# Feed-forward weights cast to bf16 in DRAM during the prefix, and loaded as bf16 in the attention

## The diff under test

Three DRAM tensors in bf16 are added. In prefix steps 4 to 13 GpSimd issues two DRAM-to-DRAM casts a step, 20 in all: 16 pieces of w_gate and w_up (two rows of chunks each), then four of w_down. In the attention the loads come from the bf16 tensors, behind a wait for all 20.

```diff
+    wgb_d = nc.dram_tensor("wgb", [2, 128, KC * DFF // 2], BF16).ap()
+    wub_d = nc.dram_tensor("wub", [2, 128, KC * DFF // 2], BF16).ap()
+    wdb_d = nc.dram_tensor("wdb", [2, 128, FH * D], BF16).ap()
...
+            pieces = []
+            for n in range(4):
+                src, dst = (w_gate_d, wgb_d) if n % 2 == 0 else (w_up_d, wub_d)
+                pieces += [(dst[n // 2][:, k * half:(k + 2) * half], src[n // 2][:, k * half:(k + 2) * half])
+                           for k in range(0, KC, 2)]
+            for hf in range(2):
+                pieces += [(wdb_d[hf][:, c0:c1], w_down_d[hf][:, c0:c1]) for c0, c1 in ((0, 6 * D), (6 * D, FH * D))]
+
+            def precast(t):
+
+                for dst, src in pieces[2 * (t - 4):2 * (t - 3)]:
+                    e.dma_start(out=dst, in_=src).then_inc(c_pre, 16)
...
                 if t == 5:
                     xg_tile(1)
+                if 4 <= t < 14:
+                    precast(t)
...
             e.wait_ge(h1s[2], 32)
+            e.wait_ge(c_pre, 320)
             for i in range(NMT):
 
                 n, q = i // 2, 4 * (i % 2)
-                dst, src = (wgH, w_gate_d)[0:2] if n % 2 == 0 else (wuH, w_up_d)
+                dst, src = (wgH, wgb_d) if n % 2 == 0 else (wuH, wub_d)
...
                 if i == NMT - 1:
                     e.wait_ge(a_mm, upos[("V", NMT - 1, 0)] + 1)
-                    e.dma_start(out=flat(wd[:, 0:FH, :]), in_=w_down_d[0]).then_inc(f_w[4], 16)
+                    e.dma_start(out=flat(wd[:, 0:FH, :]), in_=wdb_d[0]).then_inc(f_w[4], 16)
                     e.wait_ge(a_mm, len(units))
-                    e.dma_start(out=flat(wd[:, FH:FC, :]), in_=w_down_d[1]).then_inc(f_w[5], 16)
+                    e.dma_start(out=flat(wd[:, FH:FC, :]), in_=wdb_d[1]).then_inc(f_w[5], 16)
```

More of the change, by code:

```diff
@@ L265, in build_program @@
         f_pm = sem("f_pm")
-        a_rc, a_pm = sem("a_rc"), sem("a_pm")
+        a_rc, a_pm, c_pre = sem("a_rc"), sem("a_pm"), sem("c_pre")
         f_w = [sem(f"f_w{i}") for i in range(6)]
```

## What the kernel has to compute

```python
def reference(...):
    y = token_mixer(rms_norm(h, n_pre_mix), ...)          # gMLP group and RG-LRU group, one output projection
    h = h + rms_norm(y, n_post_mix)
    y = mem_cross_attention(rms_norm(h, n_pre_x), rms_norm(mem, n_mem), w_q, w_kv, w_o)
    h = h + rms_norm(y, n_post_x)
    y = swiglu(rms_norm(h, n_pre_ffn), w_gate, w_up, w_down)
    h = h + rms_norm(y, n_post_ffn)
    return h

def swiglu(h, w_gate, w_up, w_down):
    return (jax.nn.silu(h @ w_gate) * (h @ w_up)) @ w_down
```

## Where the time went without the edit

| what | value |
|---|---|
| median time | 1322.26 us |
| the profiled execution's own time, slowest core (core 7) | 1321.0 us, the span of the profile |
| spans of the cores | 1314.1 to 1321.0 us |
| TensorE busy | 1155.7 us, 87% |
| VectorE, ScalarE, GpSimd busy | 741.2, 737.6, 89.6 us |
| TensorE 180:420 | 57.82, 53.70, 55.37, 56.16 us busy in each 60 us |
| DMA share 180:420, by 60 us | 0.69, 0.32, 0.59, 0.30 |
| TensorE 872:884 and 884:900, granted clock | 0.80 and 1.00 |
| DMA w_down, issue to landing | 35.7 and 46.0 us |
| DMA w_gate pieces, issue to landing | 7.9, 18.1, 22.5 us (least, median, most) |
| wait of the first down unit on cores 0, 3, 5 | 4.8, 4.9, 5.0 us |

### Its profile

How to read it: one execution, slowest core, us unless ns; L and a number is a source line. 1 busy time by engine, 2 the same in 40 slices (tenths; PEclk the granted TensorE clock), 3 DMA queues, 4 the chain that set the end, 5 groups by cost and what they waited for, 6 DMA issues and landing times.

```text
span 1321.0 us, 22393 instructions; the slowest of 8 cores (1314.1 to 1321.0 us)
## 1 busy us (share of the span) xinstructions
PE 1155.7 (87%) x8529; PEld 827.4 (63%) x8529; DVE 741.2 (56%) x991; ACT 737.6 (56%) x1069; POOL 89.6 (7%) x129
## 2 busy tenths in 40 slices
PE   3677799989989787768799997989999999999996
PEld 1232344444444334457678786868888888888885
DVE  2789888988999877686565654213131321323131
ACT  3766678877878656786567675323323342323322
POOL 1001011111121210000000101000000000000000
PEclk9779889999999998889899998989999999999998
DMA  9455557425550512279669797941010101101000
GB/s 283 112 100 132 109 99 126 80 49 119 105 96 1 96 32 49 32 143 161 128 115 174 117 175 117 166 82 65 1 65 1 65 9 57 48 18 65 1 33 33
DMA packets 18505, 114.29 MB, mean 87 GB/s; under 512 B 2272, under 2 KB 2656, under 8 KB 11616
## 3 DMA queue, kind: packets, MB, share of 16 engines
q0 software_dynamic: 10944, 62.66, 30.4%
q1 hardware_dynamic: 7456, 50.19, 11.7%
HBM read 133.56 MB, written 33.55 MB: 127 GB/s over the span
## 4 chain that ended last, share of the span: by engine, by line
PE 54%; ACT 17%; DVE 13%; issue 11%; DMA 4%; POOL 1%; ACTq 0%; DVEq 0%; SPq 0%; POOLq 0%
ACT mem L987 15%; PE pmem L961 12%; PE pmem L946 10%; PE pmem L943 10%; PE pmem L585 6%; DVE mem L1389 5%; DVE mem L1381 4%; DMA mem<-w_down 3%; PE pmem L579 3%; PE pmem L696 3%; PE pmem L855 2%; ACT L987 2%; DVE mem L1466 2%; PE pmem L546 1%; DVE mem L1385 1%
## 5 line engine op out<-in xcount | busy, mean ns | idle before, releaser
L987 ACT ACTIVATE mem<-pmem 128x512 f32<-128x512 f32 (+7 forms) x258 | 186.0, 744 | 378.5 <-PE pmem L946 194.2
L1389 DVE SCALAR_TENSOR_TENSOR mem<-mem 128x512 f32<-128x512 f32 (+4 forms) x472 | 315.6, 736 | 144.4 <-ACT mem L987 137.4
L987 ACT ACTIVATE mem<-mem 128x512 f32<-128x512 f32 (+7 forms) x310 | 300.0, 1009 | 48.0 <-DVE mem L1389 22.7
L987 ACT ACTIVATE mem<-pmem,mem 128x256 f32<-128x256 f32 (+1 forms) x352 | 176.3, 578 | 92.4 <-PE pmem L606 41.1
L1381 DVE TENSOR_TENSOR mem<-mem,pmem 128x512 bf16<-128x512 f32 (+1 forms) x96 | 69.5, 730 | 242.4 <-ACT mem L987 242.0
L1381 DVE TENSOR_TENSOR mem<-mem 128x1024 f32<-128x1024 f32 (+3 forms) x85 | 140.3, 1667 | 84.6 <-ACT mem L987 83.0
L946 PE MATMUL pmem<-mem 128*128 128x256 bf16 x1408 | 182.5, 273 | 0.0
L943 PE MATMUL pmem<-mem 128*128 128x256 bf16 x1408 | 182.5, 273 | 0.0
L585 PE MATMUL pmem<-mem 128*128 128x512 bf16 x640 | 157.9, 404 | 18.1 <-DVE mem L1381 18.1
L961 PE MATMUL pmem<-mem 128*128 128x256 bf16 x1408 | 158.9, 275 | 6.4 <-DMA mem<-w_down 6.4
L961 PEld LDWEIGHTS pmem<-mem 128*128 128x128 bf16 x1408 | 138.9, 99 | 23.9 <-issue 6.6
(11 more groups left out here) (82 smaller groups left out, 796.1 us busy)
## 6 DMA issues: line engine op xcount, KB each, us to landing
h1d<-mem POOLq DMA_DIRECT2D x16, 1024.0 KB, 9.2
mem<-h1d SPq DMA_DIRECT2D x16, 1024.0 KB, 5.9
mem<-xs POOLq DMA_DIRECT2D x13, 1024.0 KB, 11.3
outp<-mem SPq DMA_DIRECT2D x16, 512.0 KB, 2.6
mem<-xs SPq DMA_DIRECT2D x6, 1024.0 KB, 20.6
mem<-w_uvg SPq DMA_DIRECT2D x3, 2048.0 KB, 13.3
mem<-w_gate POOLq DMA_DIRECT2D x8, 704.0 KB, 18.1
mem<-w_up POOLq DMA_DIRECT2D x8, 704.0 KB, 18.3
```

What stands on the lines that cost most here:

```text
L987: return e.activation(out=out, in_=in_, func=func, **kw)
L1389: return e.scalar_tensor_tensor(out=out, in0=a, scalar=s, in1=b, op0=op0, op1=op1)
```

## A guess before measuring

TensorE's wait for w_down after the attention was taken to lie on the path, with x tiles in the prefix at little risk: 1322 - 9 (wait and restart) + 2 (stalls) = 1315 us, range 1309 to 1322.

## On the chip

The kernel now needs 2.4% more time.

The kernel takes 1354.01 us (1353.1 to 1358.2, four runs), against 1322.26 us of the kernel before: ratio 1.024, 95% interval 1.0222 to 1.0257, so 2.4% slower. The profiled execution's slowest core is core 1, with 1351.4 us; on that core the kernel before took 1318.9 us.

What follows compares the result with a forecast made beforehand.

Steps and rivals of the forecast that it cites:

- The gain at w_down: First feed-forward tile: TensorE's 6.37 us wait for w_down's second half and 2.6 us of restarting vanish, about 9 us.
- The rate of the bf16 load: Attention's end: both w_down halves need an estimated 18 us at the non-casting queue's rate, instead of about 37 us.
- Most x tiles have some 30 us to spare: Prefix: most x tiles have that slack; the tightest, issued at 185.50, lands near 212 for statistics at 219.66.
- 2 us charged for stalls: Prefix: x tiles behind the added casts in GpSimd's queue cost 2 us in all.
- Size of the casts: Prefix: 17.3 MB of casts take about 110 us of all 16 engines, 9 us a gate/up step, 18 a down step.
- The way to the other side: Prefix: casts at half the assumed rate, four or five x tiles 3 to 4 us late, near 1328 us; slower 0.12.

## Looking back

### Why the prediction was wrong

The main cause: three pairs of casts stand ahead of x tiles in GpSimd's queue at the three places where another load stands just ahead too, the x tiles 5, 7 and 13 land 20, 21 and 29 us later, VectorE waits 50 us for them, and the prefix grows by 40.6 us on the core that is the slowest after the change, against a gain of 7.3 us in its feed-forward stage. With only those three pairs moved behind the last x tile, and the other 14 casts and all bf16 loads as in the change, the kernel took 1315.75 us instead of 1354.01. With all 20 casts in place but the attention loading from the float32 tensors again it took 1354.62, so the loss is not in the bf16 loads.

**The gain at w_down: right.** The forecast was that the 6.4 us wait of the first down unit and 2.6 us of slower matmuls behind it go, 9 us in all. The feed-forward stage fell from 496.4 us on the slowest core before to 487.2, by 9.2 us (by 7.3 in the mean of the eight cores). With only w_down cast ahead, one piece in each of the prefix steps 8 to 11, the kernel took 1314.48 us, 9 less than the 1323.5 of the kernel before.

**The rate of the bf16 load: right in kind, too high in size.** The forecast was 18 us for the two halves of w_down together, by the rate of the queue that casts nothing. On core 1 they were issued at 855.7 and 864.9 us and landed after 22.9 and 23.1 us, beside other transfers, so 32 us from the first issue to the last landing; before, the halves took 35.7 and 46.0 us on core 7. The last landing, at 888.0 us, is still 15 us ahead of the first down matmul.

**"Most x tiles have some 30 us to spare", and 2 us charged for stalls: this step failed.** The forecast took as the deadline of a tile the statistics matmul on TensorE (219.66 us for tile 7). But VectorE reads the tile first, to square it, and its program is in order: before the change it squared tile 7 at 207.37 us on core 7, 12 us ahead of the matmul. So the landing near 212 us that the forecast itself worked out for this tile was already 5 us too late.

```profile
207.37 2.29 DVE L1381 TENSOR_TENSOR mem<-mem 128x4096 bf16<-128x4096 bf16 x1
```

While VectorE waits for the tile, ScalarE waits for VectorE: 61.1 us in the prefix of core 1, against 22.0 before. Measured from landing to squares, no tile from 5 to 14 had more than 22.4 us to spare on core 1 of the kernel before, and the three that came late had:

| tile | issue to landing before | spare before | issue to landing after | later by | wait of VectorE after |
|---|---|---|---|---|---|
| 5 | 20.6 | none (it waited 0.26) | 41.0 | 20.4 | 20.6 |
| 7 | 20.1 | 1.8 | 40.7 | 20.6 | 19.0 |
| 13 | 10.7 | 18.3 | 39.2 | 28.5 | 10.3 |

In each row the wait is what is left of the delay once the spare time is used. Tile 5 the forecast did not look at. It took 20.6 us even before, while SyncE's queue was moving 2 MB of w_uvg (issued at 113.5 us) and copies from xs to h1d beside it. The backlog also reaches the tile behind a late one: tiles 6 and 8 landed 22 and 26 us later than before, more than their 14 and 18 us of spare time, and VectorE did not wait for them because the late tile ahead of each had already moved its squares back. Tiles 9 to 12 did have room with two pieces ahead of each. With only the three pairs moved no core waited for tile 6 or 8 either, and the slowest core issued its last x tile at 480.7 us (478.8 on the slowest core before). The change as made costs the prefix 40.6 us where the forecast had charged 2.

**Size of the casts: too small.** Taken were 9 us for a gate or up pair, by the mean rate of all casts into SBUF. A pair issued at 293.03 us, with the x tile before it landed and only the last us of a gMLP tile still under way, took 15.4 us for its second piece to land, and the median piece took 24 to 25 us. Tiles 5 and 7, right behind a gate or up pair, came 20 us later, where 9 had been charged. Tile 10, issued 13.5 us behind its pair, took 10.2 us, as little as before. For tile 13, the w_down pair had been put at 18 us and the delay was 28.5.

**The way to the other side.** It was named: casts slower than assumed, x tiles late, 1328 us. It had "four or five tiles late by 3 to 4 us each". In fact VectorE waited for three tiles, on core 1 for 10 to 21 us each, and for no other. A cost of 18 us a step, spread evenly, hides that the loss hangs on the few tiles behind a cast pair and another load.

**Order or traffic.** Mostly order. With the same 20 casts, each pair issued behind the next x tile instead of some us ahead of it, the kernel took 1321.89 us: 32 of the 39 us came back that separate the changed kernel from the 1314.48 us with w_down alone. The remaining 7 us are, as far as the traces show, mostly one tile (7), for which VectorE waited 9 to 11 us on four of eight cores, with a DMA share of 1.12 ahead of it on one of them where it was 0.40 before.

On core 1 the transfers of GpSimd's queue around tile 5 landed in the order of their issue: the gMLP tile of 111.19 at 124.4 us, the two casts of 113.95 at 141.4 and 154.3, x tile 5 of 119.72 at 160.7, the next gMLP tile at 164.9. The Trainium skill, "DMA: Bandwidth & Descriptors", section "Two DMAs through the same engine are not ordered", says that within one queue of one DMA engine descriptors start in order, though a later one may be done writing first; these landings agree with the first half. By its section "SWDGE vs HWDGE vs iDMA" a DMA that casts can only be issued from GpSimd, for which one queue is allocated. In the traces all casts and the x tiles are in that one queue; whether another engine could issue the casts no run here shows.

**The bf16 loads of w_gate and w_up bring nothing of their own.** The stage from the last x tile to the first gate matmul takes 345.3 to 348.5 us before and 347.7 us after on the slowest core. The loads of w_gate and w_up were not waited for before, so 16 of the 20 casts, 11.5 of 17.3 MB, were paid for nothing: the 9 us came from w_down alone.

Left open: why only cores 1, 3, 5 and 6 had tile 7 late with the casts behind the x tiles. Whether the 7 us go when the first pairs are taken away from that order was not tried.

### What to carry to other kernels

A transfer added to a queue costs what the next transfers in that queue lose beyond their spare time, so list for each of them its landing and its first reader (not the engine that uses it most), and keep the new one from standing ahead of those that another load already makes late. Work that has no deadline goes behind work that has one, into the steps without another large load. And precast only what is waited for: here the four pieces of w_down gave all of the 9 us.

### What the runs showed of the hardware

- DRAM-to-DRAM casts from float32 to bf16 slow other queues too: the plain DRAM-to-DRAM copies of 1 MB on SyncE's queue took 16.1 us in the median after on core 1, and 7.9 us before; over the eight cores 12.7 to 16.1 against 6.7 to 7.9.
- The time of the casting queue's packets is no fixed price per byte. With the casts alone added it (the queue's share times the span, on each of the eight cores) rose from 388 to 404 us to 505 to 562 us. That is 109 to 173 us by core and 131 in the mean, for the same 17.3 MB, where the mean rate of before gives 110.
- A late tile costs TensorE more than the wait: its 8 statistics matmuls take 1.89 us in the kernel before. After the late tiles 5 and 7, for which TensorE stood idle 11.81 and 9.11 us, they take 3.57 us (2.55 after tile 13). Around tile 7 the granted clock is 0.68 over 230:245 and 0.63 over 245:260, so the lower of its two levels (1.2 GHz, which is 0.5) was granted for most of that time.

```profile
163.41 3.57 PE L591 MATMUL pmem<-mem 128*128 128x512 bf16 x8 [11.81 <-DVE mem L1400]
203.70 1.89 PE L591 MATMUL pmem<-mem 128*128 128x512 bf16 x8
240.13 3.57 PE L591 MATMUL pmem<-mem 128*128 128x512 bf16 x8 [9.11 <-DVE mem L1400]
```
